# A second load of x for the next pass's norm, and mixer steps beside a pass's first tiles

## The chip, the cores and the metric

The kernel runs on 8 cores of one Trainium2 chip, one program on all of them. The metric is device time in microseconds of the slowest core; the profile is that of core 7. Engines are named as in the trace: PE is TensorE, DVE VectorE, ACT ScalarE, POOL GpSimd, SP SyncE (which issues most transfers).

## The reference, cut to what matters

One layer of a hybrid encoder, in float32. `norm` is a root-mean-square norm over the 1024 channels; the mixers are four recurrences over time.

```python
h = rmsnorm(x, norm_mix_g[l])                       # x / sqrt(mean(x*x) + eps) * g
u = jnp.einsum('btd,dc->btc', h, w_in[l])
...
y_a = rglru_mixer(...); y_b = ssd_mixer(...)         # on slices of u, states carried over time
y_c = gdn_mixer(...);   y_d = s5_mixer(...)
x = x + jnp.einsum('btc,cd->btd', concat(y_a, y_b, y_c, y_d), w_out[l])
x = x + cross_attend(rmsnorm(x, norm_cross_g[l]), mem_k, mem_v, w_cq[l], w_co[l])
x = x + swiglu(rmsnorm(x, norm_ffn_g[l]), w_ffn_gate[l], w_ffn_up[l], w_ffn_down[l])
```

`mem_k` and `mem_v` are made from `rmsnorm(mem_prompt)`.

## The kernel before, in words

**Passes.** Each core works through the whole prompt before its own 256 tokens, because the states need it, and then through a sample of 16 tokens and its own tokens. The columns are cut into passes: pass 0 has 256 columns, passes 1 to 3 have 512, pass 4 has 272. In a pass every tile of 128 outputs of `w_in` is one section `u` (24 matmuls: 8 tile rows of x, three products each, since every float32 is split into a high and a low part, `hh`/`hl` and `whi`/`wlo`). Passes 0 to 3 make 12 such tiles in the order `PREFIX_U` (10 to 13, 2 to 5, 0, 1, 16, 17), pass 4 makes 18 and then two sections `z`. A small product of 12 columns (`zs`) is made side by side with the first tile of a pass ("together", 48 matmuls, three of the one and three of the other for each tile row), and tiles 16 and 17 are made side by side too ("the last pair"). `zt` turns the small product over.

**The norm.** x itself goes into the matmuls, scaled only by the gain; the factor 1/rms (`rstd`) is put on at the eviction. Its sum of squares is made of eight squares by ScalarE (`act_square`, L850 and L854) and seven adds by VectorE (`dve_square`, L1021) into `acc`, then by one matmul with ones in the section `st` (`pe_stats`, L753), a root by ScalarE (L935) and a reciprocal by VectorE (L1158).

**Between passes.** The next pass's x must replace this pass's in `hh` and `hl`, tile row by tile row, as the last pair leaves them (semaphore `h_used`). A `Prep` item does that: SyncE loads a tile row into one of three buffers `ldb` (L1278; the fourth load waits for the first item's low part), ScalarE squares it and copies it to `hh` (L880), VectorE adds the square and makes `hl` (L1031). Items 0 to 6 belong to section 16, item 7 to section 17. After the first pair (zs and tile 10) comes `st`, and only behind it can the banks be evicted: tile 10 is evicted in the section `st`. There are three PSUM banks for all sections, taken in turn (`pe_bank`).

**The mixer.** The recurrences of the prompt run group by group (two chunks of 128 tokens, 21 sections, 20 for a group that follows in the same pass) on the outputs of the pass before. `weave` puts the mixer's sections between the steps of the dense sections on every engine; `PLAN[i]` is how many stand beside section i, made by `spread_over_windows` in proportion to `dense_columns`. Pass 1 carries nine setup sections and one group, passes 2 to 4 two groups each (41 sections), the memory stage (k and v of `mem_prompt`) the last, 67 sections. A window begins behind the section `st` of its pass, so none stands beside the first pair. A group's first section loads its inputs (`sp_inputs`: keys and values `in_q`, then `in_l`, `in_x`, `in_z`) once all tiles of the pass before are stored (`Q_END`), squares the keys (L2031), and forms their norm (root L2046, reciprocal L2686, L2689); the next one begins with transposes of keys (L1421).

**Weights.** `raw` is loaded, ScalarE makes `whi` (L843) and VectorE `wlo` (L1012), two sections ahead; twelve tiles' halves are kept in DRAM (`kept_dram`) and loaded in later passes. SyncE's queue is in program order: weights, kept halves, stores of the section two back (L1287), loads of x.

## Time and profile before

| | |
|---|---|
| time, median of 3 runs | 1512.43 us (1510.5 to 1517.29) |
| profiled execution: span of core 7 | 1506.9 us (its own time is not given; the spans of the cores run from 1485.1 to 1506.9) |
| busy, share of the span | PE 79%, DVE 62%, ACT 38%, POOL 17%, DMA queue 37.5% |
| granted clock, median of each die | 0.881 and 0.881 |
| chain that ended last | PE 38%, DVE 24%, DMA 11%, ACT 11% |
| pass 1, 2, 3, 4, memory stage begin at | 103, 278, 476, 667, 882 us |

The span is the time from the first to the last instruction of the core; the time has the launch and the end around it. Busy shares are means over stages with different limits. In a timeline the number in brackets is the engine's idle time before the instruction, behind it what ended it. PEclk is the clock granted to TensorE, 1.0 being 2.4 GHz.

### The profile page before, as it was taken

The numbers are of one execution on the slowest core, as the hardware profiler recorded it, in microseconds if no ns is written. First come the engines' busy times: TensorE is split into PE (matmuls) and PEld (weight loads), VectorE is DVE, ScalarE is ACT, GpSimd is POOL, SyncE is SP. The second block draws the span as 40 slices with busy tenths as digits, with TensorE's granted clock in tenths as the row PEclk, the third lists the DMA queues.
The fourth block names the chain that finished last, engine by engine and source line by source line (L and its number), as shares of the span: only waits on it lengthen the run. The fifth ranks groups of instructions, "written<-read, shape, count | busy, mean of one in ns | idle before, by whom it ended". The sixth has DMA issues, their size and how long they took to land.

```text
span 1506.9 us, 28066 instructions; the slowest of 8 cores (1485.1 to 1506.9 us)
## 1 busy us (share of the span) xinstructions
PE 1190.3 (79%) x10827; PEld 1031.5 (68%) x10827; DVE 932.2 (62%) x2050; ACT 578.1 (38%) x986; POOL 252.4 (17%) x694
## 2 busy tenths in 40 slices
PE   4756588679897798978888867677676888999994
PEld 3634477458685586766878756566676858999994
DVE  5657376466674666755858548585742636666655
ACT  4431552242513515236154154435232535444342
POOL 3610205003132023230310402223110000000000
PEclk8878799889998899997979878787876989999997
DMA  6682332614135142333512250211136404555552
GB/s 182 191 256 94 122 120 99 209 43 157 67 108 158 73 135 71 118 100 138 170 51 100 73 148 16 75 50 49 51 100 197 154 15 126 163 174 170 167 168 88
DMA packets 82214, 178.77 MB, mean 119 GB/s; under 512 B 12144, under 2 KB 42256, under 8 KB 81696
## 3 DMA queue, kind: packets, MB, share of 16 engines
q1 hardware_dynamic: 81440, 176.41, 37.5%
q8 instruction: 86, 1.41, 0.4%
q10 hardware_dynamic: 640, 0.56, 0.1%
q14 instruction: 48, 0.39, 0.1%
HBM read 145.37 MB, written 31.57 MB: 117 GB/s over the span
## 4 chain that ended last, share of the span: by engine, by line
PE 38%; DVE 24%; DMA 11%; ACT 11%; DVEq 8%; issue 4%; ACTq 2%; POOL 0%; POOLq 0%; SPq 0%
DMA raw_sb<-w 7%; PE banks L437 6%; PE banks L1696 6%; PE banks L438 6%; PE banks L439 5%; DVE wlo_sb L1012 5%; ACT whi_sb L843 4%; DVE uc_sb L1105 3%; PE banks L1421 2%; DMA ldb_sb<-x_t 2%; DVE k_sq_sb L2686 2%; PE banks L1848 2%; DVE rstd_sb L1158 1%; DVEq L1087 1%; PE banks L1798 1%
## 5 line engine op out<-in xcount | busy, mean ns | idle before, releaser
L437 PE MATMUL banks<-hh_sb,whi_sb 128*128 128x272 f32 (+3 forms) x1136 | 406.3, 358 | 75.4 <-DVE wlo_sb L1012 30.8
L438 PE MATMUL banks<-hh_sb,wlo_sb 128*128 128x272 f32 (+3 forms) x1136 | 378.3, 333 | 0.0
L439 PE MATMUL banks<-hl_sb,whi_sb 128*128 128x272 f32 (+3 forms) x1136 | 377.2, 332 | 0.0
L437 PEld LDWEIGHTS banks<-hh_sb,whi_sb 128*128 128x128 f32 x1136 | 233.8, 206 | 105.4 <-issue 39.7
L439 PEld LDWEIGHTS banks<-hl_sb,whi_sb 128*128 128x128 f32 x1136 | 233.7, 206 | 14.0
L1012 DVE TENSOR_TENSOR wlo_sb<-raw_sb,whi_sb 128x1024 fp32r<-128x1024 f32 x136 | 168.6, 1241 | 120.1 <-ACT whi_sb L843 119.3
L438 PEld LDWEIGHTS banks<-hh_sb,wlo_sb 128*128 128x128 f32 x1136 | 234.8, 207 | 9.8
L843 ACT ACTIVATE whi_sb<-raw_sb 128x1024 fp32r<-128x1024 f32 x136 | 142.7, 1051 | 96.4 <-DMA raw_sb<-w 81.8
L1105 DVE SCALAR_TENSOR_TENSOR uc_sb<-ust_sb,par_sb,uc_sb 128x512 f32<-128x512 f32 (+1 forms) x120 | 83.4, 695 | 21.0 <-ACT uc_sb L906 13.2
L920 ACT ACTIVATE uc_sb<-uc_sb 128x512 f32<-128x512 f32 (+2 forms) x44 | 23.6, 537 | 189.2 <-DVE uc_sb L1105 159.6
L437 PE MATMUL banks<-g_hi_sb,whi_sb 128*128 128x272 f32 x176 | 53.4, 303 | 9.6 <-DVE x_sb L1214 5.5
L906 ACT ACTIVATE uc_sb<-ust_sb,par_sb 128x512 f32<-128x512 f32 (+1 forms) x40 | 30.4, 760 | 74.2 <-DVEq L1087 69.2
L1021 DVE TENSOR_TENSOR acc_sb<-acc_sb,sqb_sb 128x512 f32<-128x512 f32 (+3 forms) x63 | 33.0, 524 | 35.5 <-ACT sqb_sb L854 32.0
L1696 PE MATMUL banks<-lg_sb,T_sb 64*64 64x64 f32 x1120 | 46.6, 223 | 8.8 <-DVE lg_sb L2736 8.7
L1696 PEld LDWEIGHTS banks<-lg_sb,T_sb 64*64 64x64 f32 x1120 | 38.8, 136 | 19.7 <-DVE lg_sb L2736 11.8
L439 PE MATMUL banks<-g_lo_sb,whi_sb 128*128 128x272 f32 x176 | 52.2, 296 | 0.0
L438 PE MATMUL banks<-g_hi_sb,wlo_sb 128*128 128x272 f32 x176 | 52.0, 295 | 0.0
L2181 POOL TENSOR_SCALAR tk_sb<-tk_sb 128x16 f32<-128x16 f32 (+1 forms) x8 | 2.5, 307 | 280.3 <-ACTq L2017 280.3
L1696 PEld LDWEIGHTS banks<-lg_sb,dec_sb 64*64 64x64 f32 x1120 | 36.8, 138 | 17.5 <-issue 8.1
L1696 PE MATMUL banks<-lg_sb,dec_sb 64*64 64x64 f32 x1120 | 42.3, 225 | 5.3 <-DVEq L2752 3.3
L1158 DVE RECIPROCAL rstd_sb<-rms_sb 128x512 f32<-128x512 f32 (+4 forms) x9 | 21.0, 2337 | 41.0 <-ACTq L936 40.9
L437 PE MATMUL banks<-hh_sb,ws_hi_sb 128*12 128x512 f32 (+2 forms) x40 | 15.8, 395 | 37.3 <-DVEq L1072 19.6
(492 smaller groups left out, 2411.3 us busy)
## 6 DMA issues: line engine op xcount, KB each, us to landing
raw_sb<-w SPq DMA_DIRECT2D x136, 512.0 KB, 3.7
whi_sb<-kept_dram SPq DMA_DIRECT2D x42, 512.0 KB, 5.1
wlo_sb<-kept_dram SPq DMA_DIRECT2D x42, 512.0 KB, 6.2
uc_dram<-uc_sb SPq DMA_DIRECT2D x36, 256.0 KB, 2.3
in_p_sb<-uc_dram SPq DMA_DIRECT2D x14, 512.0 KB, 5.6
kept_dram<-whi_sb SPq DMA_DIRECT2D x12, 512.0 KB, 5.6
kept_dram<-wlo_sb SPq DMA_DIRECT2D x12, 512.0 KB, 6.6
ldb_sb<-x_t SPq DMA_DIRECT2D x24, 256.0 KB, 4.4
```

What stands on the lines that cost most here:

```text
L437: eng.matmul(out, xh, yh, start=first, stop=False)
L438: eng.matmul(out, xl, yh, start=False, stop=False)
L439: return eng.matmul(out, xh, yl, start=False, stop=last)
L843: eng.activation(whi[n % SPLITS][:, 0:wide], raw[m % RAWS][:, 0:wide], ACT.Copy).then_inc(w_hi_done, 1)
L906: eng.activation(out[:, 0:n], u[:, 0:n], ACT.Identity, scale=wc, bias=b).then_inc(tap_done, 1)
L1012: eng.tensor_tensor(wlo[n % SPLITS][:, 0:wide], raw[m % RAWS][:, 0:wide], whi[n % SPLITS][:, 0:wide].bitcast(F32), ALU.subtract).then_inc( ...
L1021: eng.tensor_tensor(a, a, sqb[:, sq % 2, 0:wide], ALU.add).then_inc(sq_used, 1)
L1105: last = eng.scalar_tensor_tensor(out[:, 0:n], u[:, tap:tap + n], wc, out[:, 0:n], ALU.mult, ALU.add)
L1158: eng.reciprocal(scale[:, 0:s.a + s.b], rms[:, 0:s.a + s.b]).then_inc(rstd_done, 1)
L1421: last = eng.transpose(banks[:, bank, col + j * P:col + j * P + P], src, ident[:])
L1696: last = eng.matmul(banks[r, bank, col + h * 64:col + h * 64 + 64], left(h, r), right(h, r), start=True, stop=True)
L1848: last = eng.matmul(banks[:, 7, o:o + 64], lam_t[:, part, s, :], s5_u[:, :, s * 32:s * 32 + 32], start=True, stop=True)
```

## The change

The next pass's squares no longer come from its `Prep` items. Eight sections of the running pass (from its fifth or, in pass 0, sixth) get a list `stats` with one item each: SyncE loads the tile row of the next pass's x into the same ring `ldb`, ScalarE squares it behind the section's own eviction work, and VectorE adds the square in the section behind. The section `st` with the sum, root and reciprocal stands ahead of the last pair (in pass 4, for the memory's norm, ahead of the two `z` sections). The `Prep` items load x once more and only copy. Pass 0's own norm stays as it is.

Since the factor is there before a pass begins, the first pair is evicted at once (`dve_small`), and mixer sections are planned beside it: `zs` counts as two tiles in `dense_columns`. The inputs of a group are loaded part by part: keys and values wait for the first 4 tiles stored, `in_x` for 8, `in_l` for 10; `in_z` is issued seven sections later and waits for 12.

```diff
+    def ahead(first, at, kind, p, ni):
+        for k in range(KD):
+            secs[first + k].stats = [Prep(kind, p, k, -1, ni)]
+        secs.insert(at, sums(p, ni) if kind == "A" else Sec("st", LAST, MEM, MEM // P, nf=1, ni=ni))
...
-        out = [Sec("zs", p, nf=1, hi=hi, ni=ni), u[0], sums, u[1], Sec("zt", p, nf=1)] + u[2:]
+        out = [Sec("zs", p, nf=1, hi=hi, ni=ni), u[0]] + [sums(p, ni)] * (p == 0) + [u[1], Sec("zt", p, nf=1)] + u[2:]
...
-        out[1:1] = [Sec("st", LAST, MEM, MEM // P, nf=1, ni=ni)]
...
+            ahead(first + (5 if p == 1 else 4), len(secs) - 2, "A", p, n)
...
+    ahead(first + 4, len(secs) - 2, "M", LAST, n)
...
-        at = [i for i in range(first + (0 if SECS[first].kind == "k" else 2), end) if may_follow(i)]
-        if name != "setup" and together(end + 1):
-            at.append(end + 1)
+        at = [i for i in range(first + (2 if name == "setup" else 0), end) if may_follow(i)]
...
-    return dict(u=KD * cols(s.p), k=KD * MEM, v=1.5 * KD * MEM).get(s.kind, 0)
+    return dict(u=KD * cols(s.p), zs=2 * KD * cols(s.p), k=KD * MEM, v=1.5 * KD * MEM).get(s.kind, 0)
...
-    return 1 if i and together(i - 1) else STEPS.get(SECS[i].kind, 1)
+    if i and together(i - 1) or FIRST_OF_H[i] and evicted_at(i) is SECS[i]:
+        return 1
+    return STEPS.get(SECS[i].kind, 1)
...
+            for item in s.stats:
+                eng.wait_ge(ld_loaded[item.ld % LDS], 16 * LD_LOADS[item.ld])
+                act_square(eng, h_source(item), item.ni, item.k, item.sq, h_cols(item))
...
+            for item in SECS[i - 1].stats if i else ():
+                dve_square(eng, item.ni, item.k, item.sq, item.n, h_cols(item))
...
+            if i and SECS[i - 1].kind == "zs" and s.p:
+                dve_small(eng, SECS[i - 1])
...
+                    if last.hi < 0:
+                        eng.wait_ge(sq_done, last.n + 1)
...
+            if i + 1 < len(SECS):
+                sp_tiles(eng, SECS[i + 1].stats)
...
-                sp_inputs(eng, g)
+                sp_inputs(eng, g, (0, 1, 2))
             for n in range(sections_of_mixer(g)):
+                if n == 7 and not begins_early(g):
+                    sp_inputs(eng, g, (3,))
...
-            for name, to, tile, n in (("in_q", K_IN, 10, 4), ("in_l", LRU_IN, 0, 2), ("in_x", X_IN, 2, 4), ("in_z", U_IN, DU, 2)):
+            first = Q_END[PASS_OF[g]] - len(PREFIX_U)
+            for j in which:
+                name, to, tile, n, upto = (("in_q", K_IN, 10, 4, 4), ("in_x", X_IN, 2, 4, 8), ("in_l", LRU_IN, 0, 2, 10),
+                                           ("in_z", U_IN, DU, 2, 12))[j]
+                for slot in range(UCS):
+                    eng.wait_ge(uc_stored[slot], stored(first + upto, slot))
...
-                for slot in range(UCS):
-                    eng.wait_ge(uc_stored[slot], stored(Q_END[PASS_OF[g]], slot))
```

## Rows read from the trace of the kernel before

**Rows 1.** Which stages: busy us of each engine, instructions, granted clock, DMA share

```profile
300.00:470.00 170.00, 146.72 (x1630) 117.21 (x1629) 112.42 (x257) 62.19 (x107) 44.05 (x134) 0.92 0.28 93
...
681.00:860.00 179.00, 151.42 (x1764) 135.93 (x1764) 120.49 (x358) 69.33 (x123) 37.38 (x134) 0.84 0.30 101
```

**Rows 2.** TensorE's timeline, boundary of passes 1 and 2: start, duration, idle before

```profile
256.99 0.76 PE L437 MATMUL banks<-hh_sb,whi_sb 128*128 128x512 f32 x1 [3.15 <-DVE wlo_sb L1012]
...
278.11 0.59 PE L437 MATMUL banks<-hh_sb,ws_hi_sb 128*12 128x512 f32 x1 [5.70 <-DVEq L1072]
...
284.28 0.39 PE L437 MATMUL banks<-hh_sb,whi_sb 128*128 128x512 f32 x1
...
291.68 0.39 PE L439 MATMUL banks<-hl_sb,whi_sb 128*128 128x512 f32 x1
...
298.01 0.77 PE L437 MATMUL banks<-hh_sb,whi_sb 128*128 128x512 f32 x1 [5.08 <-DVEq L1165]
...
310.65 1.97 PE L1421 MATMUL banks<-ident_sb,in_p_sb 128*128 128x128 f32 x8 [4.96 <-DVE in_p_sb L2689]
```

**Rows 3.** VectorE's timeline at the same boundary

```profile
275.73 0.69 DVE L1021 TENSOR_TENSOR acc_sb<-acc_sb,sqb_sb 128x512 f32<-128x512 f32 x1 [0.19 <-issue]
...
277.12 0.69 DVE L1071 TENSOR_TENSOR uc_sb<-banks,rstd_sb 128x512 f32<-128x512 f32 x1
...
293.71 3.35 DVE L1158 RECIPROCAL rstd_sb<-rms_sb 128x512 f32<-128x512 f32 x1 [13.05 <-ACTq L936]
```

**Rows 4.** ScalarE's timeline at the same boundary, the squares of the keys

```profile
299.50 0.61 ACT L2031 ACTIVATE k_sq_sb<-in_p_sb 128x512 f32<-128x512 f32 x1
```

**Rows 5.** VectorE's timeline, last single tiles of passes 2 and 3

```profile
451.79 0.31 DVE L1085 COPY ust_sb<-halo_sb 128x3 f32<-128x3 f32 x1 [2.72 <-PE banks L439]
...
453.60 2.42 DVE L1105 SCALAR_TENSOR_TENSOR uc_sb<-ust_sb,par_sb,uc_sb 128x512 f32<-128x512 f32 x3 [0.53 <-ACT uc_sb L906]
...
646.64 0.31 DVE L1085 COPY ust_sb<-halo_sb 128x3 f32<-128x3 f32 x1 [2.72 <-PE banks L439]
```

**Rows 6.** SyncE's issues at the boundary of passes 1 and 2

```profile
262.96 7.73 SPq L1278 DMA_DIRECT2D ldb_sb<-x_t  x5
...
287.47 1.98 SPq L2979 DMA_DIRECT2D in_p_sb<-uc_dram  x4
```

**Rows 7.** TensorE's timeline: where the other passes begin, and their heads

```profile
103.46 0.58 PE L437 MATMUL banks<-hh_sb,ws_hi_sb 128*12 128x512 f32 x1 [10.36 <-DVEq L1072]
...
181.30 1.71 PE L1421 MATMUL banks<-ident_sb,in_p_sb 128*128 128x128 f32 x8 [4.37 <-DVE in_p_sb L2689]
...
476.11 0.39 PE L437 MATMUL banks<-hh_sb,ws_hi_sb 128*12 128x512 f32 x1 [1.96 <-DVEq L1072]
...
505.92 1.97 PE L1421 MATMUL banks<-ident_sb,in_p_sb 128*128 128x128 f32 x8 [2.04 <-DVE in_p_sb L2689]
...
667.11 0.29 PE L437 MATMUL banks<-hh_sb,ws_hi_sb 128*12 128x272 f32 x1 [1.53 <-DVEq L1072]
...
690.19 1.97 PE L1421 MATMUL banks<-ident_sb,in_p_sb 128*128 128x128 f32 x8 [2.52 <-DVE in_p_sb L2689]
...
899.25 1.54 PE L1421 MATMUL banks<-ident_sb,m_in_q_sb 128*128 128x128 f32 x6 [9.21 <-DMA m_in_q_sb<-uc_dram]
```

**Rows 8.** The key tile in_p between 270 and 320 us: landing of its loads

```profile
DMA to landing us min/median/max: 4.9/5.7/6.4
```

**Rows 9.** VectorE's timeline in pass 0: taps, then the split

```profile
43.68 1.61 DVE L1105 SCALAR_TENSOR_TENSOR uc_sb<-ust_sb,par_sb,uc_sb 128x256 f32<-128x256 f32 x3 [0.31 <-ACT uc_sb L906]
45.21 1.22 DVE L1012 TENSOR_TENSOR wlo_sb<-raw_sb,whi_sb 128x1024 fp32r<-128x1024 f32 x1
```

**Rows 10.** VectorE's timeline in pass 1, the first rotation

```profile
123.06 0.22 DVE L2661 TENSOR_TENSOR bt_sb<-rot_sb 128x64 f32<-128x64 f32 x1
```

**Rows 11.** VectorE's timeline in the memory stage, the norm's reciprocal

```profile
913.25 1.77 DVE L1158 RECIPROCAL rstd_sb<-rms_sb 128x258 f32<-128x258 f32 x1
```

**Rows 12.** ScalarE's timeline between passes 2 and 3

```profile
470.16 0.72 ACT L880 ACTIVATE hh_sb<-ldb_sb,par_sb 128x512 fp32r<-128x512 f32 x1 [4.23 <-PE banks L439]
```

More of the change, by code:

```diff
@@ L197, in spread, with sums @@
             s.preps += items[i * n:(i + 1) * n]
+    def sums(p, ni):
+        return Sec("st", p, norm_cols(p), tiles(p) if p == LAST else 0, nf=1, ni=ni)
+    def ahead(first, at, kind, p, ni):
+        for k in range(KD):
+            secs[first + k].stats = [Prep(kind, p, k, -1, ni)]
+        secs.insert(at, sums(p, ni) if kind == "A" else Sec("st", LAST, MEM, MEM // P, nf=1, ni=ni))
     def stage_a(p, hi, ni):
@@ L202, in stage_a @@
         u = [Sec("u", p, j, i, (("w", WU + j),), 1, hi=hi, ni=ni) for i, j in enumerate(order)]
-        sums = Sec("st", p, norm_cols(p), tiles(p) if p == LAST else 0, nf=1, ni=ni)
-        out = [Sec("zs", p, nf=1, hi=hi, ni=ni), u[0], sums, u[1], Sec("zt", p, nf=1)] + u[2:]
+        out = [Sec("zs", p, nf=1, hi=hi, ni=ni), u[0]] + [sums(p, ni)] * (p == 0) + [u[1], Sec("zt", p, nf=1)] + u[2:]
         if p == LAST:
@@ L265, in schedule @@
         groups = [g for g in range(GN) if PASS_OF[g] == p - 1]
-        windows.append((tuple(groups) if p else "setup", first, len(secs) - 1))
+        windows.append((tuple(groups) if p else "setup", first, len(secs) - (p == LAST)))
     h, n = new_h("M", LAST), new_norm("M", LAST)
+    ahead(first + 4, len(secs) - 2, "M", LAST, n)
+    windows[-1] = windows[-1][:2] + (len(secs) - 1,)
     secs[-1].preps = preps("M", LAST, h, n)
@@ L290, in schedule @@
         s.squares = squares
-        for x in s.preps:
+        for x in s.preps + s.stats:
             if x.kind in "AMY":
                 x.ld, ld = ld, ld + 1
-            if x.kind in "AM":
+            if x.kind in "AM" and (x.hi < 0 or x.hi == 0):
                 x.n, n = n, n + 1
@@ L322 @@
 ST_END = {s.ni: s.f + s.nf for s in SECS if s.kind == "st"}
-LD_PREP = {x.ld: x for s in SECS for x in s.preps if x.ld >= 0}
+LD_PREP = {x.ld: x for s in SECS for x in s.preps + s.stats if x.ld >= 0}
 N_LD = len(LD_PREP)
@@ L330 @@
     SQ_COUNT.update((ni, sq + 1) for ni, k, sq, n in _s.squares if k)
-    SQ_COUNT.update((x.ni, x.sq + 1) for x in _s.preps if x.sq >= 0)
+    SQ_COUNT.update((x.ni, x.sq + 1) for x in _s.preps + _s.stats if x.sq >= 0)
 Q_END = [max(s.q + s.nf for s in SECS if s.kind in ("u", "z") and s.p == p) for p in range(NP)]
@@ L376, in may_follow @@
 def may_follow(i):
-    return SECS[i].kind == "k" or not (SECS[i + 1].kind == "st" or together(i - 1))
+    return SECS[i].kind == "k" or not (SECS[i + 1].kind == "st" and SECS[i + 1].ni == SECS[i].ni or together(i - 1))
 CHUNK_SECTIONS, SCALAR_SECTIONS, PAIR_SECTIONS, N_SETUP = 21, 4, 21, 18
@@ L402, in steps_of @@
         return KD
-    return 1 if i and together(i - 1) else STEPS.get(SECS[i].kind, 1)
+    if i and together(i - 1) or FIRST_OF_H[i] and evicted_at(i) is SECS[i]:
+        return 1
+    return STEPS.get(SECS[i].kind, 1)
 def mixers_after(i, step):
-    return min(PLAN[i], (step + 1) * (PLAN[i] + 1) // steps_of(i))
+    return min(PLAN[i], (step + 1) * (PLAN[i] + 1) // steps_of(i)) if steps_of(i) > 1 else 0
 W_SPLIT, W_KEPT, W_LOAD, KEPT, SEEN = [], [], [], {}, {}
@@ L1147, in dve_second, with dve_small @@
                 dve_norm_tail(eng, SECS[i])
+        def dve_small(eng, small):
+            n, bank = cols(small.p), bank_in(eng, small.f)
+            eng.tensor_tensor(rms[0:N_SMALL, 0:n], bank[0:N_SMALL, 0:n], rstd[0:N_SMALL, small.ni % 2, 0:n], ALU.mult)
+            eng.drain().then_inc(free[small.f % 3], 1)
         def dve_section(eng, i):
@@ L1160, in dve_section @@
                 if SECS[i - 2].kind == "zs":
-                    small = SECS[i - 2]
-                    bank = bank_in(eng, small.f)
-                    eng.tensor_tensor(rms[0:N_SMALL, 0:n], bank[0:N_SMALL, 0:n], scale[0:N_SMALL, 0:n], ALU.mult)
-                    eng.drain().then_inc(free[small.f % 3], 1)
+                    dve_small(eng, SECS[i - 2])
             for item in early_preps(s):
@@ L1265, in sp_tiles @@
                     last = LD_PREP[item.ld - LDS]
-                    eng.wait_ge(hl_done, KD * last.hi + last.k + 1)
+                    if last.hi < 0:
+                        eng.wait_ge(sq_done, last.n + 1)
+                    else:
+                        eng.wait_ge(hl_done, KD * last.hi + last.k + 1)
                 n, t0 = h_cols(item), token_at(PASSES[item.p][0])
```

5 lines of the change are left out of this document (3 added, 2 removed).

## The prediction

> **What bounds the kernel now.** I read the cores first (the table ahead has them): both dies have the same granted clock, so core 7, the slowest, can stand for all. Its span is 1506.9 us. The runs shown have a median of 1512.43 us; the page gives no time of its own for the profiled execution, so I take 1512.4 - 1506.9 = 5.5 us for what lies around a span, and make the sum against the span.
>
> Then the windows by stage [rows 1]. In the stretch between two passes' boundaries TensorE is busy 146.7 of 170 us: the dense columns and the mixer's small matmuls share one in-order queue and fill it, so work moved within a pass gains only the idle time that it covers. In pass 4 it is 151.4 of 179, where the mixer's chain sets more of the pace, and in the memory stage the first input alone is waited for 9.21 us [rows 7].
>
> Then TensorE's timeline at a boundary, which shows what the change is after [rows 2]. Between pass 1 and pass 2 it reads like this: TensorE waits 3.15 us before the last pair of tiles (so the tile before it ended at 253.84), 5.70 us before the first pair of the new pass, 5.08 us before its third tile, and 4.96 us before the first transposes of keys (310.65), which I call the head. The 5.08 us are the wait for the norm: sum, root, then a reciprocal of 3.35 us [rows 3]. The mixer does nothing between its last update, which VectorE makes ahead of the eviction at 277.12 [rows 3], and the squares of the keys at 299.50 [rows 4].
>
> **The change, part by part.** *The norm wait after the first pair* goes, 5.08 us here [rows 2]; what that gives is reckoned below through the heads. With it go the squares and adds from the last pair (an add is 0.69 us [rows 3]).
>
> *The new sum before the last pair.* The eighth square is taken in the section just before it, and its add stands on VectorE behind that tile's eviction and three taps. In pass 2, where nothing is late, the eviction starts at 451.79 as the columns end, and the taps end at 456.02 [rows 5]; the add (0.69) and the sum (about 0.7, half rate) put the last pair at 457.4, 5.7 us later than now. In pass 1 the same reckoning from 256.99 [rows 2] gives 263.0, and in pass 3, whose last tile is evicted from 646.64 and which has a split of weights and short sums beside it [rows 5], 652.8. All eight sections' work is queued ahead of this wait, and behind it on TensorE stands the whole last pair. Also the reciprocal now stands on VectorE ahead of the next pass's low parts.
>
> What hides this? Today the last pair is stretched by the ring of three tiles: SyncE's five loads of x take 7.73 us to issue, each waiting for a low part [rows 6], and the pair's first bank is evicted only at 277.12 [rows 3]. Without adds the pair needs 48 matmuls at 0.231 us ((291.68 - 284.28) / 32 [rows 2]) = 11.1 us, 2.7 us for the half rate after the stop (15 matmuls from 278.11 to 284.28 in 6.17 us instead of 3.5 [rows 2]), 2.1 for three mixer steps, some 2 of waits and 1 for the eviction: 18.9 us. So the new pass begins at 281.9 instead of 278.11 (+3.8), at 476.3 instead of 476.11 (+0.2), and at 671.7 instead of 667.11 (+4.6) [rows 2, 7].
>
> *The mixer beside the first pair.* The key load no longer waits for the whole pass's stores, so SyncE issues it right after the last update and the store of the pair's first tile, some 0.5 us into the new pass, not at 287.47 [rows 6]. It lands 4.9 us later at the earliest [rows 8]. From squares of keys to head are 310.65 - 299.50 = 11.2 us [rows 2, 4], two table loads, a root and a reciprocal of ScalarE and VectorE in series. So the head comes 16.6 us after the pass begins: 298.5 (12.1 earlier), 492.9 (13.0 earlier), 688.3 (1.9 earlier; its pair has 272 columns and ends early today). TensorE waits there for the load and again for the head: it has only two steps, 12 matmuls, to put before it, where 60 stood before. The 48 owed are done later: 11.1 us. In pass 4, 42 matmuls of 272 columns, 0.13 us each, are 5.5. Net: pass 2 -1.0, pass 3 -1.9, pass 4 +3.6.
>
> By the Trainium skill, *DMA: Bandwidth & Descriptors*, in the section on the anatomy of one DMA, a transfer costs about 2 us fixed and the rest is bandwidth. A 512 KB load alone would then need 3.2 us, an estimate from that page; no row here shows in_p that quick (4.9 us at the least [rows 8]), and by the page the three heads would come 1.7 us sooner each, which would put the sum at -16 instead of -11.
>
> *Pass 0.* It carries seven adds of 512 columns (the first square is written in place). There VectorE sets the pace: taps, split of the next weights and eviction follow one another without a gap [rows 9]. So 7 x 0.69 = 4.8 us are added. At its boundary the low parts start behind the reciprocal, +3.4: pass 1 begins at 111.7 instead of 103.46 [rows 7]. Five of the remaining setup steps then stand beside its first pair; VectorE's rotations can begin 4 us into the pass, behind its last low part; today it is 19.6 (123.06 - 103.46 [rows 7, 10]). And the evictions and taps that stand among them today, some 7 us, come behind them. So the head stands 181.30 - 103.46 - 15.6 - 7 = 55.2 us into the pass: at 166.9 instead of 181.30, 14.4 earlier, with 33 matmuls (7.6 us) owed: -6.8.
>
> *The memory stage.* The squares, the adds and the reciprocal (1.77 us [rows 11]) leave it; the mixer's first input there is waited for 9.21 us [rows 7], behind VectorE's low parts and clearing. I take 1.7 us from the adds and 1.8 from the reciprocal: -3.5. The new sum there stands ahead of the z tiles, six sections behind its last add, beside idle ScalarE and VectorE: nothing.
>
> *Within the passes.* The same 41 mixer steps have 288 matmuls beside them instead of 264: 0.14 us more cover per step, at some eight places where TensorE waits, in four passes: -4.8. Against it stand 14 adds of 0.69 us and 14 of about half the columns on VectorE. Bounds: nothing, if all lie where VectorE waits anyway, and 15 us if each delays the mixer. VectorE is busy 66% of such a stretch while TensorE is busy 86% [rows 1], so I take it near the low end: +3. The 40 more loads of x (8.5 MB over 800 us, beside DMA shares of 0.3 [rows 1]) cost nothing; ahead of them in SyncE's queue stand stores of two sections back. Each of them waits for the square three tiles back, and behind it in that queue stand the next section's weight loads, for which ScalarE's split and then TensorE wait; a section lies between. If that cover failed, ScalarE would stand for a landing, some 4 us a section.
>
> Sum: -6.8 - 1.0 - 1.9 + 3.6 - 3.5 - 4.8 + 3 = -11.4. Span 1495.5, time 1501.
>
> **The rivals.** *A: the mixer's chain is the bound everywhere.* Then the owed columns fit into waits, and each head's lead counts whole: 14.4 + 12.1 + 13.0 + 1.9 + 3.5 = 45 us, 1467 us. For it: the waits of 5 us at every head. Against it: 86% of TensorE in mid-pass.
>
> *B: the trade is even.* TensorE is the bound, what leaves the boundary comes back before the last pair and beside the first, and no cover is gained: within 7.5 us of 1512. For it: pass 2 and pass 3 come out at 1 and 2 us in my own working.
>
> *C, slower: the new sum isn't absorbed.* If the lows only start behind the reciprocal and the ring of three loads then takes as long as now, each new pass begins 5.2 + 3.35 = 8.5 us late instead of 0.2 to 4.6. Over three boundaries that is 17 us more, and some 5 in pass 0's: +11 against now, 1523 us. It turns the sum's sign from a mean delay of some 6 us. For it: the ring is what stretches the pair today [rows 6]. Against it: between passes 2 and 3 ScalarE's copy for the sixth low part waited 4.23 us for TensorE's columns and not for a load [rows 12].
>
> **How the numbers follow.** A measurement of this kernel tells about 0.5% (7.5 us) from no change. Mine has 0.45, A (with what lies halfway to it) 0.13, B 0.22, C 0.20. Mine alone is 1492 to 1508, by the add's bounds and 3 us either way in each head's start. The range holds mine, B, most of C and the first third of the way to A: 1484 to 1522. Faster is most of mine, and A; B and the slow end of mine are within; slower is C. Faster by over 0.5%: 0.50, within: 0.29, slower: 0.21.
>
> **What would show it.** A wait of about 5 us before the sum (L753's line) at each pass's end, on the adds; the reciprocal of the norm ahead of the last low parts; no wait on the norm before the third tile; the key load's issue some 0.5 us behind the new pass's first matmul, and two waits of 4 to 6 us inside the first pair. Passes begin 4, 0 and 5 us later. I am wrong if the last pair's stretch is more than 24 us (C), if mid-pass idle of TensorE falls by more than 10 us a pass (A), or if pass 0 grows by much more than 6 us, as it would if the second loads starve the weights' split there.

## The result and the profile after

The changed kernel takes 1527.67 us in the median of four runs (1520.81 to 1533.65) against 1512.37 us of the kernel before. The ratio is 1.0108, 95% interval 1.0079 to 1.0138. It is slower, where the forecast had 1501 us. In two of the four runs one die has a lower granted clock (0.84 and 0.86 beside 0.88), and these are the two longer ones; the other two took 1523.57 and 1520.81 us, so the loss is 10 to 15 us. The profiled execution took 1523.57 us with a span of 1521.8 us, and core 4 is the slowest.

The line numbers are those of the changed kernel: L437 to L439 are now L447 to L449, L753 is L763, L1021 is L1034, L1158 is L1181, L1421 is L1445. The rows of the change are of core 4, unless another is named. First TensorE's timeline at the boundary between passes 1 and 2; it answers to [rows 2].

```profile
269.19 2.08 PE L763 MATMUL banks<-acc_sb,ones_sb 128*128 128x512 f32 x2 [9.23 <-DVE acc_sb L1034]
...
289.20 0.59 PE L447 MATMUL banks<-hh_sb,ws_hi_sb 128*12 128x512 f32 x1 [4.32 <-DVEq L1085]
...
298.05 2.07 PE L1739 MATMUL banks<-k_sq_sb,bones_sb 128*128 128x256 f32 x4 [5.53 <-ACT k_sq_sb L2055]
...
308.54 1.65 PE L1445 MATMUL banks<-ident_sb,in_p_sb 128*128 128x128 f32 x8 [4.35 <-DVE in_p_sb L2713]
```

The norm wait of 5.08 us after the first pair is gone. In its place stands one of 9.23 us ahead of the sum (on all eight cores), and two of 5.53 and 4.35 us inside the first pair. VectorE's timeline shows what the sum waits for, and its reciprocal ahead of the low parts; it answers to [rows 3].

```profile
256.79 0.42 DVE L2784 TENSOR_TENSOR T_sb<-dec_sb,banks 128x256 f32<-128x256 f32 x1 [4.69 <-PE banks L1838]
258.62 1.17 DVE L2793 SCALAR_TENSOR_TENSOR p_gdn_sb<-p_gdn_sb,tsc_sb,banks 64x64 f32<-64x64 f32 x4 [1.41 <-PE banks L1847]
259.91 2.42 DVE L1118 SCALAR_TENSOR_TENSOR uc_sb<-ust_sb,par_sb,uc_sb 128x512 f32<-128x512 f32 x3
262.24 1.22 DVE L1025 TENSOR_TENSOR wlo_sb<-raw_sb,whi_sb 128x1024 fp32r<-128x1024 f32 x1
263.55 0.69 DVE L1034 TENSOR_TENSOR acc_sb<-acc_sb,sqb_sb 128x512 f32<-128x512 f32 x1
...
264.33 0.69 DVE L1099 TENSOR_TENSOR ust_sb<-banks,rstd_sb 128x512 f32<-128x512 f32 x1
...
265.93 2.42 DVE L1118 SCALAR_TENSOR_TENSOR uc_sb<-ust_sb,par_sb,uc_sb 128x512 f32<-128x512 f32 x3 [0.53 <-ACT uc_sb L916]
268.44 0.69 DVE L1034 TENSOR_TENSOR acc_sb<-acc_sb,sqb_sb 128x512 f32<-128x512 f32 x1
272.04 3.35 DVE L1181 RECIPROCAL rstd_sb<-rms_sb 128x512 f32<-128x512 f32 x1 [2.91 <-ACTq L946]
```

TensorE's columns of the last single tile ended at 269.19 - 9.23 = 259.96. VectorE evicts that tile only at 264.33, because it still has the taps of the tile before (the three L1118 operations), a weight split and the seventh add to do. Then eviction, taps and the eighth add follow. So the 9.23 us are 4.4 of backlog and 4.8 of the chain that the forecast had counted.

The backlog is not want of time. Ahead of those taps VectorE stood idle for 4.69 and 1.41 us: in its program order two steps of a mixer update (L2784, L2793) come first, and they wait for matmuls (L1838, L1847) that TensorE makes only in the second half of the last single tile. The kernel before has such a wait (5.12 us) in pass 1 too; at the ends of passes 2 and 3 it has none. After the change they have one, as mixer steps now begin earlier in the pass; in pass 2:

```profile
462.19 0.42 DVE L2784 TENSOR_TENSOR T_sb<-dec_sb,banks 128x256 f32<-128x256 f32 x1 [8.01 <-PE banks L1838]
```

The other sums and passes' begins on TensorE (for [rows 7]), and the first wait for weights in pass 0:

```profile
57.90 0.58 PE L447 MATMUL banks<-hh_sb,whi_sb 128*128 128x256 f32 x1 [8.48 <-DVE wlo_sb L1025]
...
98.96 2.08 PE L763 MATMUL banks<-acc_sb,ones_sb 128*128 128x512 f32 x2 [13.82 <-DVE acc_sb L1034]
...
117.16 0.58 PE L447 MATMUL banks<-hh_sb,ws_hi_sb 128*12 128x512 f32 x1 [8.97 <-DVEq L1085]
...
470.56 2.08 PE L763 MATMUL banks<-acc_sb,ones_sb 128*128 128x512 f32 x2 [6.79 <-DVE acc_sb L1034]
...
488.21 0.39 PE L447 MATMUL banks<-hh_sb,ws_hi_sb 128*12 128x512 f32 x1 [1.53 <-DVEq L1085]
...
671.39 1.29 PE L763 MATMUL banks<-acc_sb,ones_sb 128*128 128x276 f32 x2 [6.27 <-DVE acc_sb L1034]
...
688.99 0.28 PE L447 MATMUL banks<-hh_sb,ws_hi_sb 128*12 128x272 f32 x1 [0.94 <-DVEq L1085]
...
915.64 1.54 PE L1445 MATMUL banks<-ident_sb,m_in_q_sb 128*128 128x128 f32 x6 [5.21 <-DMA m_in_q_sb<-uc_dram]
```

What held up the weights at 57.90 is in ScalarE's timeline. The stats square waits 5.60 us for its second load; behind it stand a table load and the split.

```profile
52.90 0.63 ACT L864 ACTIVATE sqb_sb<-ldb_sb 128x512 f32<-128x512 f32 x1 [5.60 <-DMA ldb_sb<-x_t]
53.55 1.28 ACT L2147 ACT_TABLE_LOAD   x1
...
55.53 1.06 ACT L853 ACTIVATE whi_sb<-raw_sb 128x1024 fp32r<-128x1024 f32 x1 [0.48 <-issue]
```

The first three loads of mixer inputs, in SyncE's issues ([rows 6]; the second and third are `in_x` and `in_l`), ScalarE's squares of the keys ([rows 4]) and the landings between 285 and 320 us ([rows 8]):

```profile
289.44 1.54 SPq L3010 DMA_DIRECT2D in_p_sb<-uc_dram  x3
```

```profile
297.37 0.63 ACT L2055 ACTIVATE k_sq_sb<-in_p_sb 128x512 f32<-128x512 f32 x1 [7.58 <-DMA in_p_sb<-uc_dram]
```

```profile
DMA to landing us min/median/max: 2.8/8.4/9.0
```

The 2.8 us of the last view are the load of `in_z` at 302.89, which stands alone and has half the key load's size (two tiles, 256 KB, against four, 512 KB).

**Where the time went.** In TensorE's timeline the dense matmuls can be counted, 24 to a tile, so the begin of every tile is known on each of the eight cores. The table gives durations, each the median of the eight cores (so a column need not add up exactly); the last row is the median span less the median begin of the memory stage. The columns named e are the experiments below.

| us | before | after | e3 | e4 | e6 | e7 | e9 |
|---|---|---|---|---|---|---|---|
| start to pass 0's last pair | 83.6 | 98.6 | 96.0 | 99.4 | 91.2 | 93.8 | 91.5 |
| that pair | 18.7 | 16.8 | 18.5 | 16.1 | 18.1 | 16.1 | 18.5 |
| pass 1 to its last single tile | 138.9 | 131.2 | 131.6 | 137.2 | 133.1 | 127.9 | 134.3 |
| that tile (and the sum's wait) | 14.8 | 20.9 | 16.0 | 21.1 | 16.2 | 19.8 | 16.2 |
| last pair | 19.1 | 18.5 | 20.5 | 17.8 | 18.7 | 17.0 | 19.2 |
| pass 2 to its last single tile | 157.4 | 159.4 | 160.3 | 155.0 | 161.5 | 158.8 | 156.6 |
| that tile | 13.9 | 21.8 | 16.1 | 20.4 | 16.9 | 19.2 | 17.1 |
| last pair | 21.8 | 17.5 | 22.0 | 19.3 | 18.3 | 17.9 | 20.2 |
| pass 3 to its last single tile | 155.8 | 157.5 | 156.3 | 155.0 | 157.1 | 158.0 | 153.8 |
| that tile | 13.9 | 26.2 | 17.4 | 21.8 | 18.9 | 23.9 | 16.1 |
| last pair | 17.8 | 15.4 | 19.1 | 17.1 | 19.5 | 15.1 | 19.6 |
| pass 4 | 215.9 | 206.1 | 207.3 | 216.7 | 207.1 | 210.8 | 206.4 |
| memory stage and all behind | 624.6 | 621.8 | 619.5 | 619.5 | 618.5 | 616.7 | 618.2 |

Each column is one execution. What a difference must exceed to tell something shows where the program is the same: pass 0's first row lies between 83.6 and 85.6 in the five kernels that leave pass 0 as it was (before, e1, e8, e10, e12), and the last row between 616.7 and 623.0 in the thirteen that have the memory's norm ahead.

Pass 0 grows by 15.0 us. At each later boundary the last single tile grows by 6.1, 7.9 and 12.3 and the pair gives 0.6, 4.3 and 2.4 back. Pass 1 wins 7.7 inside; passes 2 and 3 lose 2.0 and 1.7, about as much as such a comparison can tell. Pass 4's gain of 9.8 comes with a higher clock. The windows of the same core 4, before and then after: the last tiles of pass 3, then pass 4 (columns as in [rows 1]).

```profile
631.20:665.40 34.20, 28.78 (x218) 22.64 (x217) 22.76 (x50) 10.30 (x21) 19.09 (x55) 0.95 0.20 57
665.40:881.40 216.00, 180.25 (x1992) 162.47 (x1992) 135.21 (x383) 85.62 (x151) 37.51 (x134) 0.87 0.35 118
```

```profile
647.30:689.00 41.70, 32.23 (x146) 25.83 (x145) 22.14 (x42) 10.76 (x18) 12.14 (x37) 0.75 0.19 47
689.00:898.00 209.00, 173.28 (x1989) 155.29 (x1990) 136.84 (x389) 87.75 (x156) 39.28 (x134) 0.90 0.40 127
```

The granted clock of the last tiles falls from 0.95 to 0.75, and TensorE is busy 3.4 us longer there, though it has 146 matmuls there in place of 218; in pass 4 it rises from 0.87 to 0.90, and it is busy 7.0 us less. Over the eight cores the medians are 1.00 to 0.75 and 0.86 to 0.92, and busy time goes +5.1 and -10.1 us. The two stretches together take 247.6 us before and 247.7 after.

That is no ground for calling pass 4's gain chance. The nine kernels that have both an early norm and mixer steps beside pass 4's first pair (the change, e1, e2, e3, e5, e6, e9, e11, e12) take 206 to 208 us there, e7 takes 211; the four that lack one of the two (before, e4, e8, e10) take 216 to 219. And e9 keeps the gain with the last tiles at a clock of 0.95: 242.1 us for the two stretches together. So the gain belongs to the change; whether the clock is its cause or goes with it is not shown.

### The profile page after: what moved, and what is told of

Its sections match the earlier page's. It is cut to its first block, busy times and chain, and to the rows that moved or that the text cites. A ratio compares the mean times of both kernels' runs of the same rounds, so it can differ in the third digit from the quotient of the medians.

```text
span 1521.8 us, 28162 instructions; the slowest of 8 cores (1501.2 to 1521.8 us)
## 1 busy us (share of the span) xinstructions
PE 1193.3 (78%) x10827; PEld 1035.4 (68%) x10827; DVE 936.0 (62%) x2050; ACT 574.3 (38%) x982; POOL 248.8 (16%) x694
## 3 DMA queue, kind: packets, MB, share of 16 engines
q8 instruction: 86, 1.41, 0.4%
## 4 chain that ended last, share of the span: by engine, by line
PE 35%; DVE 25%; DMA 13%; ACT 10%; DVEq 8%; issue 5%; ACTq 2%; SPq 1%; POOL 0%; POOLq 0%
DMA raw_sb<-w 7%; PE banks L1720 6%; PE banks L447 6%; DVE wlo_sb L1025 5%; PE banks L448 5%; PE banks L449 5%; ACT whi_sb L853 5%; DVE uc_sb L1118 3%; DMA ldb_sb<-x_t 2%; DMA in_p_sb<-uc_dram 2%; PE banks L1445 2%; DVE k_sq_sb L2710 2%; PE banks L1872 1%; PE banks L1822 1%; DVE acc_sb L1034 1%
## 5 line engine op out<-in xcount | busy, mean ns | idle before, releaser
L447 PE MATMUL banks<-hh_sb,whi_sb 128*128 128x272 f32 (+3 forms) x1136 | 401.9, 354 | 54.0 <-DVE wlo_sb L1025 28.3
L448 PE MATMUL banks<-hh_sb,wlo_sb 128*128 128x272 f32 (+3 forms) x1136 | 374.5, 330 | 0.0
L449 PE MATMUL banks<-hl_sb,whi_sb 128*128 128x272 f32 (+3 forms) x1136 | 373.6, 329 | 0.0
L447 PEld LDWEIGHTS banks<-hh_sb,whi_sb 128*128 128x128 f32 x1136 | 232.2, 204 | 82.0 <-DVE wlo_sb L1025 34.0
L449 PEld LDWEIGHTS banks<-hl_sb,whi_sb 128*128 128x128 f32 x1136 | 230.5, 203 | 13.8
L1118 DVE SCALAR_TENSOR_TENSOR uc_sb<-ust_sb,par_sb,uc_sb 128x512 f32<-128x512 f32 (+1 forms) x120 | 84.0, 700 | 15.7 <-ACT uc_sb L916 8.2
L1720 PE MATMUL banks<-lg_sb,T_sb 64*64 64x64 f32 x1120 | 49.4, 231 | 17.5 <-DVE lg_sb L2760 17.5
L447 PE MATMUL banks<-g_hi_sb,whi_sb 128*128 128x272 f32 x176 | 51.9, 295 | 7.3 <-DVE x_sb L1233 5.6
L449 PE MATMUL banks<-g_lo_sb,whi_sb 128*128 128x272 f32 x176 | 50.9, 289 | 0.0
L1044 DVE SCALAR_TENSOR_TENSOR hl_sb<-ldb_sb,par_sb,hh_sb 128x512 fp32r<-128x512 f32 (+2 forms) x48 | 29.2, 619 | 32.7 <-ACT hh_sb L890 32.1
L1720 PE MATMUL banks<-T_sb,lg_sb 64*64 64x64 f32 x1120 | 48.3, 230 | 0.0
L890 ACT ACTIVATE hh_sb<-ldb_sb,par_sb 128x512 fp32r<-128x512 f32 (+2 forms) x48 | 29.0, 614 | 49.4 <-DMA ldb_sb<-x_t 21.6
L447 PE MATMUL banks<-hh_sb,ws_hi_sb 128*12 128x512 f32 (+2 forms) x40 | 19.0, 475 | 34.6 <-DVE hl_sb L1044 18.8
```

The source lines that it names most:

```text
L447: eng.matmul(out, xh, yh, start=first, stop=False)
L448: eng.matmul(out, xl, yh, start=False, stop=False)
L449: return eng.matmul(out, xh, yl, start=False, stop=last)
L890: eng.activation(hh[:, item.k, 0:n], src, ACT.Copy, scale=h_gain(item.kind, item.k)).then_inc(hh_done, 1)
L1044: eng.scalar_tensor_tensor(low, src, h_gain(item.kind, item.k), high, ALU.mult, ALU.subtract).then_inc(hl_done, 1)
L1118: last = eng.scalar_tensor_tensor(out[:, 0:n], u[:, tap:tap + n], wc, out[:, 0:n], ALU.mult, ALU.add)
```

## The experiments

All were timed in five rounds beside the kernel before. Chips differ by some us, so "as a time" below is the ratio times 1512.4. The change's own ratio rests on four runs; beside 1522 to 1529 us for it, smaller differences are read from the stages.

**e1: pass 1's norm as before.**

```diff
-        out = [..., u[0]] + [sums(p, ni)] * (p == 0) + ...
+        out = [..., u[0]] + [sums(p, ni)] * (p <= 1) + ...
-            ahead(first + (5 if p == 1 else 4), len(secs) - 2, "A", p, n)
+            if p > 1:
+                ahead(first + 4, len(secs) - 2, "A", p, n)
...
-        at = [i for i in range(first + (2 if name == "setup" else 0), end) if may_follow(i)]
+        at = [i for i in range(first + (2 if name == "setup" or 0 in name else 0), end) if may_follow(i)]
...
```

> Pass 1's norm is as in the kernel before: its squares come from the items of the last pair of pass 0, its sum stands behind pass 1's first pair, no mixer step beside that pair. Passes 2 to 4 and the memory's norm stay changed. Theory (three places: pass 0 grows by 13 us through the second loads; each later boundary by 4 to 10 us through the wait before the sum; pass 1 and pass 4 win some 8 to 10 us inside through the earlier head): pass 1 begins at 102 to 104 us instead of 115.5, pass 1 loses its 7.7 us of lead, so the time falls from 1527 to 1519 to 1524. Rival 'what pass 0 loses is absorbed later anyway, the boundaries decide': 1525 to 1530. Rival 'pass 1's lead is worth nothing': 1512 to 1516.

Ratio 1.0090 (1.0056 to 1.0123), as a time 1526. Pass 0's last pair begins at 85.4 us, pass 1 at 104.8. But pass 1 then takes 142.0 us to its last single tile, and its last two stretches 39.8 us against 33.9 before, so pass 2 begins 8.0 us late instead of 11.1. Time and stages fit the first rival: what pass 0 loses comes back behind it, and the start of the memory stage is the same as the change's (889.6 and 889.2 us). Whether pass 1's gain came from its early norm or from the mixer steps beside its first pair, this run, which undoes both, can't tell; without the steps alone (e4) 6.0 of the 7.7 us go, with the norm late and the steps kept (e12, against e9) 4.7.

**e2: squares behind the splits.**

```diff
             act_splits(...)
+            for item in SECS[i - 1].stats if i else ():
+                eng.wait_ge(ld_loaded[item.ld % LDS], 16 * LD_LOADS[item.ld])
+                act_square(...)
             act_second(eng, i - 1)
...
-            for item in s.stats:
...
```

> The change with one move: ScalarE takes a stats square behind the next section's weight splits instead of ahead of them. Nothing is left out. Theory (in pass 0 ScalarE stands for the landing of the second load ahead of the split of the next weights, and VectorE and TensorE behind it): the last pair of pass 0 begins at 88 to 91 us instead of 98.6 (the kernel before: 83.6), time 1515 to 1521. Rival 'the seven adds on VectorE and the half MB more per tile on the queue cost it': the last pair still begins at 96 to 99, time 1525 to 1529. In passes 1 to 4 both expect nothing from it, since kept halves need no split there.

Ratio 1.0067 (1.0042 to 1.0093), 1522.5. Pass 0's last pair begins at 95.8 us: only 2.8 of the 15.0 us. The first tile that was held up now takes 7.1 us instead of 11.1 (5.6 before). The sum's wait there is 13.1 us against 13.6 (medians of the cores), so that is the larger part of the rest. The theory was right on the place and wrong on its size.

**e3: the last add a section earlier.**

```diff
-            secs[first + k].stats = [Prep(kind, p, k, -1, ni)]
+            secs[first + max(k - 1, 0)].stats.append(Prep(kind, p, k, -1, ni))
```

> The change with the first two stats items in one section, so that the last square and add lie a whole section ahead of the sum. Nothing is left out. Theory (the sum's wait on the last adds is a loss of 6 to 8 us at each boundary, most of which does not come back): no wait before the sum above 2 us in passes 1 to 3, the stretch of the last single tile falls from 20.9, 21.8 and 26.2 us by 5 to 8 each, new passes begin 3 to 6 us earlier each, time 1510 to 1518. Rival 'the ring of three loads and the reciprocal set when the new pass can begin': the last pair's stretch grows by what the wait gives up (from 18.5, 17.5, 15.4 to 21 or more), time 1523 to 1528. Rival 'VectorE is late by mixer work and not by the add': the wait moves to the eviction or to the lows, time 1523 to 1528 with the wait named elsewhere.

Ratio 1.0042 (1.0016 to 1.0069), 1519. The sum's waits fall from 13.6, 9.2, 7.0, 6.3 us to 9.7, 4.3, 2.2, 2.0 (medians of the cores). What is left is VectorE's backlog, for the seventh add also stands behind a tile's taps. Part of the gain went into the wait for the pair's first bank, which VectorE evicts behind reciprocal and low parts: at the boundary of passes 1 and 2 it grew from 3.8 to 5.9 us (medians; from 4.6 to 10.2 on single cores). The pairs grow by 2.0, 4.5 and 3.7 us, the tiles ahead shrink by 4.9, 5.7 and 8.8. The first theory and the first rival hold in part.

**e4: no mixer steps beside the first pairs.**

```diff
-        at = [i for i in range(first + (2 if name == "setup" else 0), end) if may_follow(i)]
+        at = [i for i in range(first + (2 if SECS[first].kind == "zs" else 0), end) if may_follow(i)]
```

> The change without mixer steps beside a pass's first pair (windows begin two sections later, as in the kernel before); the early sum and the part-wise input loads stay. Nothing is left out. Theory (the earlier head is worth something only where the mixer's chain sets the pace: pass 1's setup and pass 4): passes 2 and 3 take 157 to 161 us from begin to last single tile as now (159.3 and 157.6), pass 4 goes back from 206 to 214 to 217 and pass 1 from 131 to 136 to 140, time 1538 to 1548. Rival 'the trade is even everywhere, TensorE is the bound': 1524 to 1530, pass 4 stays at 204 to 208.

Ratio 1.0113 (1.0081 to 1.0145), 1529.5, not to be told from the change. Yet the stages differ: pass 1 loses 6.0 us, passes 2 and 3 win 4.4 and 2.5, and last tiles of pass 3 with pass 4 take 255.7 instead of 247.7. So mixer steps beside the first pair pay in passes 1 and 4 and cost in 2 and 3. The time was overestimated, as the stages of passes 2 and 3 were taken to be indifferent.

The run also shows what the idle waits of VectorE cost the sum. At the end of pass 2 the mixer's update no longer stands ahead of the taps, VectorE is ready when the columns end, and the sum waits 5.26 us; by the medians 5.2 us in passes 2 and 3, against 7.0 and 6.3 in the change. Core 4, VectorE's eviction and TensorE's sum:

```profile
463.69 0.17 DVE L1098 COPY ust_sb<-halo_sb 128x3 f32<-128x3 f32 x1 [1.57 <-PE banks L449]
...
468.90 2.08 PE L763 MATMUL banks<-acc_sb,ones_sb 128*128 128x512 f32 x2 [5.26 <-DVE acc_sb L1034]
```

**e5: both moves, e2 and e3.**

> The two moves of the second and third experiment together: the stats square behind the next weight splits, and the first two stats items in one section. Nothing is left out. Theory (they cure different waits: the square ahead of the split in pass 0, and the sum behind the last add at four boundaries): the gains add, the ratio to the kernel before is 0.998 to 1.002 (1509 to 1515 us), pass 0's last pair begins at 91 to 94 us. Rival 'both cure the same wait of pass 0': 1515 to 1518, the last pair of pass 0 begins at 95 to 96.

Ratio 1.0048 (1.0025 to 1.0072), 1520. Pass 0's last pair begins at 92.3, so there the gains add; but the time is no better than e3's alone, and the ratio misses the forecast. The pairs stand at 20.3, 21.3 and 19.9 us.

**e6: the reciprocal behind the low parts.**

```diff
-            if s.kind == "st":
+            if s.kind == "zs" and s.p or s.kind == "st" and not (s.p and NS[s.ni][0] == "A"):
...
                 eng.reciprocal(...)
```

> The kernel of the two moves, and VectorE takes the next pass's reciprocal (3.35 us at 512 columns) in the section of the new pass's first pair instead of ahead of the low parts. Nothing is left out. Theory (the reciprocal holds up the low parts, these the ring of three loads, and these the new pass's begin): the stretch from the last pair's first matmul to the new pass's falls from 20.5, 22.0, 19.1 us by 2 to 4 each, in pass 0 too, and the time is 6 to 12 us below the kernel of the two moves. Rival 'the landing of the reloads alone sets the stretch': it stays within 1 us and so does the time. Rival 'the reciprocal then holds up the keys' norm': passes begin earlier, but the time from begin to last single tile grows by 2 to 4 us each, time within 3 us.

Ratio 1.0014 (0.9996 to 1.0032), 1514.5, 5 us below e5. The pairs shrink from 20.3, 21.3 and 19.9 us to 18.7, 18.3 and 19.5. So the reciprocal did hold up the pairs of passes 1 and 2, where it takes 3.35 us; in pass 3, where it takes 1.9, the gain of 0.4 us shows nothing. The time is a little short of the 6 to 12 us that were expected. Pass 1 pays 3.1 us for it inside (133.1 against 130.0 in e5), as the third of the expectations had it.

**e7: squares and adds of one column.**

```diff
-                act_square(eng, h_source(item), item.ni, item.k, item.sq, h_cols(item))
+                wide = 1 if item.k else h_cols(item)
+                act_square(eng, h_source(item)[:, 0:wide], item.ni, item.k, item.sq, wide)
...
-                dve_square(eng, item.ni, item.k, item.sq, item.n, h_cols(item))
+                dve_square(eng, item.ni, item.k, item.sq, item.n, 1)
```

> The change, with seven of the eight stats squares and all seven adds cut to one column (the sum of squares is left out but for its first term, so the later values are not the reference's); the second loads stay whole and are waited for. It prices the engines' time in the stats. Theory (in mid-pass the adds and squares lie beside slack, in pass 0 they stand in VectorE's chain): pass 0's last pair begins 3 to 5 us earlier than 98.6, passes 2 and 3 take 157 to 160 us from begin to last single tile as now, the wait before the sum shrinks by 1 us, time 1519 to 1525. Rival 'VectorE's adds are the cost of the change': 1508 to 1515, and passes 2 and 3 are 4 us shorter each. Rival 'only the loads count': 1526 to 1530.

Ratio 1.0030 (1.0003 to 1.0056), 1517. That is 12 us (1528.7 - 1516.9) for 35 adds and their squares by the ratios; beside the change's two shorter runs it would be 5, and by the median spans of the two profiled executions it is 17. An add of 0.69 us now takes 0.16:

```profile
L1035 DVE TENSOR_TENSOR acc_sb<-acc_sb,sqb_sb x7: 159/159/160, 56.9 to 94.0; 128x1 f32<-128x1 f32 x7
```

So 21 x 0.53 + 14 x 0.28 = 15 us left VectorE (0.45 us the narrower add), and a good part of them came off the time: 4.8 in pass 0, 3.3 in pass 1, 1.1 to 2.6 at each sum. The first rival was near, though in the middle of passes 2 and 3 the time hardly moves (158.8 and 158.0), and pass 4 takes 4.7 us longer.

**e8 and e10: how much of the change can stay without the early norms.** e8 keeps the memory's norm, the part-wise loads, and mixer steps beside the first pair of passes 1 and 4; e10 is e8 without those steps.

```diff
-        out = [..., u[0]] + [sums(p, ni)] * (p == 0) + ...
+        out = [..., u[0]] + [sums(p, ni)] + ...
-            ahead(first + (5 if p == 1 else 4), len(secs) - 2, "A", p, n)
...
-        at = [i for i in range(first + (2 if name == "setup" else 0), end) if may_follow(i)]
+        at = [i for i in range(first + (2 if SECS[first].kind == "zs" and SECS[first].p not in (1, LAST) else 0), end) if may_follow(i)]
...
```

> The norms of passes 1 to 4 as in the kernel before (squares from the last pair's items, sum behind the first pair, no second loads); of the change there stay the memory's norm ahead, the part-wise input loads, and mixer steps beside the first pair in passes 1 and 4 alone. Nothing is left out. Theory (what the change wins is the earlier head in passes 1 and 4 and the memory's norm, and the head does not need the early norm): pass 0's last pair at 83 to 85 us, boundaries as before, pass 4 takes 206 to 210 instead of 215.9, pass 1 132 to 137 instead of 138.9, time 1494 to 1503. Rival 'without the early norm the mixer steps beside the pair push the sum and the evictions back by what they win': 1508 to 1515, the third tile's wait grows. Rival 'pass 4's lead is lost in the memory stage': 1506 to 1511.

> Of the change only the memory's norm ahead (second loads of the memory's x beside pass 4's tiles, sum ahead of the z tiles) and the part-wise input loads stay; norms of passes 1 to 4 as in the kernel before, no mixer step beside a first pair. Nothing is left out. Theory (the one part of the change that pays, worth 3 to 4 us, as the forecast had it): time 1503 to 1509 on a base of 1512, ratio 0.995 to 0.999, all passes as in the kernel before within 1 us. Rival 'its seven adds and loads in pass 4 cost what it gives': ratio 1.000 to 1.003, pass 4 longer by 3 us.

e8: ratio 0.9975 (0.9954 to 0.9996), 1508.6. Pass 0's last pair begins at 84.3, pass 1 wins 1.6 inside, and last tiles of pass 3 with pass 4 take 248.9, no less than before. Without the early norm the third tile of pass 4 waits longer for it (5.31 us in place of 3.19, core 4), as the first rival had it. e10: ratio 0.9999 (0.9975 to 1.0023). All behind pass 4 is 2.8 us shorter, but pass 4 is 3.3 longer (219.2): so by the stages the memory's adds, squares and loads cost what its early norm gives, as e10's rival had it; the time alone can't tell the two.

**e9: early norms with both moves and the late reciprocal (e6), mixer steps beside the first pair in passes 1 and 4 alone.**

```diff
+        at = [i for i in range(first + (2 if SECS[first].kind == "zs" and SECS[first].p in (0, 2, 3) else 0), end) if may_follow(i)]
```

> The kernel of the sixth experiment (early norms, squares behind the splits, two stats items in the first section, late reciprocal) with mixer steps beside the first pair in passes 1 and 4 alone. Nothing is left out. Theory (in passes 2 and 3 the steps beside the first pair stand before waits for the key load and the keys' norm that nothing covers, and cost 3 to 4 us each; the early norm by itself gives 1 to 2 there): passes 2 and 3 take 153 to 157 us from begin to last single tile instead of 161.5 and 157, time 6 to 10 us below the sixth, ratio to the kernel before 0.993 to 0.998. Rival 'the trade in passes 2 and 3 is even': ratio 1.000 to 1.003.

Ratio 0.9956 (0.9935 to 0.9978), 1505.7: faster than both kernels, 9 us below e6 and inside its expectation. Passes 2 and 3 take 156.6 and 153.8, and the sums there wait 1.6 and 0.7 us, less than e6's 2.2 and 2.0. TensorE at boundary 2 to 3 (core 5), where 6.79 and 1.53 us stood in the change:

```profile
456.98 1.13 PE L763 MATMUL banks<-acc_sb,ones_sb 128*128 128x512 f32 x2 [1.59 <-DVE acc_sb L1034]
...
477.96 0.40 PE L447 MATMUL banks<-hh_sb,ws_hi_sb 128*12 128x512 f32 x1 [2.03 <-DVEq L1085]
```

**e11: the second loads cut to 16 columns.**

```diff
+                if item.hi < 0 and item.ni > 1:
+                    n, src = 16, src[:, 0:16]
                 eng.dma_start(ldb[:, item.ld % LDS, 0:n], src)...
```

> The change, with the second loads of passes 2 to 4 and of the memory cut to 16 columns (the squares then read what the buffer held, so later values are not the reference's); issues, waits, squares and adds stay. It prices the traffic of the second loads (40 loads less 8 of pass 1). Theory (the traffic is beside slack): the time stays within 3 us of the change (1524 to 1530), the key loads still land in 7.5 us or more. Rival 'the second loads slow the keys' and kept halves' landing and so the passes': 1515 to 1521, in_p lands in 5.6 to 6.5 us, passes 2 and 3 shorter by 2 us or more each.

Ratio 1.0076 (1.0047 to 1.0104), 1524; its interval overlaps the change's, so the traffic may be worth 5 us or nothing. The key tile's loads land in 6.5 us instead of 8.0 (median of 14), but passes 2 and 3 stay at 159.3 and 157.2. Nor can the 6.5 be put down to the traffic: with all second loads whole the same median is 6.3 in e2, 6.4 in e3 and 5.7 in e5.

**e12: e9 with pass 1's norm as before** (the edits of e1 on top, the steps beside pass 1's first pair stay).

> The kernel of the ninth experiment, but the norm of pass 1 as in the kernel before (its squares from the last pair's items of pass 0, its sum behind pass 1's first pair; mixer steps stay beside that pair). Nothing is left out. Theory (pass 0 has no room for the early norm: it costs 8 us there and gives 4 to 5 back inside pass 1): pass 0's last pair at 84 to 86 us instead of 91.5, pass 1 takes 137 to 141 to its last single tile instead of 134.3, the time 1 to 4 us below the ninth, ratio 0.992 to 0.996. Rival 'pass 1's setup chain is the bound and takes the lead back whole': ratio 0.996 to 1.000.

Ratio 0.9953 (0.9930 to 0.9976), 1505.3, not to be told from e9. Pass 0's last pair begins at 85.6 and pass 1 takes 139.0, both as the theory had them: 5.9 us less in pass 0, 4.7 more in pass 1. The memory stage begins 3.5 us earlier than in e9, and is itself 4.8 us longer (623.0 and 618.2), though its program is the same. So an early norm of pass 1 gives back most of what it costs; whether the rest is worth 1 to 4 us stays open.

## Why the prediction was wrong, step by step

- **The wait before the sum** was forecast as about 5 us, the chain eviction, taps, add, sum. That chain is right (4.8 us at 264.33 to 269.13). What failed is the assumption that VectorE stands ready when TensorE's columns end. It was taken from [rows 5], where VectorE waits for the columns; after the change it waits before that, for mixer matmuls in the midst of the tile, and the taps of the tile before come late (in pass 1 a split and an add stand behind them as well: 4.4 us). Measured 9.2, 7.0 and 6.3 us; where e4 takes the mixer's update away from there, in passes 2 and 3, the wait is 5.2 us, as forecast.
- **What hides it.** The stretch from sum to new pass, forecast as 18.9, is 19.6, 18.6 and 17.6 (medians of the cores). That was right. But from last single tile to new pass the growth is 5.5, 3.6 and 9.9 us where 3.8, 0.2 and 4.6 were forecast; of the last one 5.1 us are busy time at the lower clock.
- **Pass 0** is the largest miss. The forecast had 4.8 us of adds ahead of the last pair; in e7, with adds and squares cut, that pair begins 4.8 us earlier. It left out the sum's own wait there (13.6 us, which in part replaces 8 us of waiting for weights: that tile takes 19.3 instead of 12.4), and took the load's landing ahead of the split as covered (5.60 us on ScalarE; e2 gives 2.8 us back). Measured +15.0, of which 6.9 us lie in the last single tile and 5.5 in the one that was held up. The text had named starved splits as what would make it wrong.
- **The head.** The key load is issued 0.24 us into the pass (forecast 0.5), and from squares to head are 11.2 us, as forecast. But at the boundary of passes 1 and 2 the load lands 7.9 us after its issue and not 4.9. By the cores' medians the key load of passes 2, 3 and 4 lands in 7.7, 5.9 and 4.9 us; before they were 4.1, 3.9 and 3.9, issued 7 to 11 us into the pass. The second loads are not what holds it: with them cut down (e11) the three are 7.7, 5.8 and 5.0, and without them in passes 1 to 3 (e10) 9.9, 5.8 and 5.2. The load now goes out at the begin of the pass, between the loads and stores of kept halves; which of these holds it was not taken apart. The heads stand 19.1, 17.3 and 16.4 us into passes 2 to 4 (forecast 16.6) and 56.3 in pass 1 (forecast 55.2), by the cores' medians. By the Trainium skill, *DMA: Bandwidth & Descriptors*, section on the anatomy of one DMA, whose figures are for transfers that GpSimd issues, the estimate was 3.2 us for such a load alone. The quickest key load on the profiled core before took 3.85 us (at 483.79, with three more right behind it), and none on core 4 after took less than 5.15.
- **The cover within the passes** was credited with 4.8 us and VectorE's 28 added operations charged with 3. e4 shows the sign: in passes 2 and 3 steps beside the first pair cost 4.4 and 2.5 us. The waits of 5.53 and 4.35 us with nothing beside them are the likely reason, which no run tried by itself. e7 shows the price of the stats: 12 us in all by the ratios, 5 to 17 by the other readings, against 3. (The sum's own term for the cover, 0.14 us at eight places in four passes, is 4.5 and not 4.8.)
- **The memory stage** was credited with 3.5 us and measured 2.8, which is less than this stage differs between runs of one program (616.7 to 623.0). Its first input is waited for 5.3 us in place of 9.6 (medians), but stands as late in the stage, at 17.3 us in place of 17.5. And e10 shows 3.3 us more in pass 4, which the forecast put at nothing.

In a sum of stages, forecast and measured (medians of begins): up to pass 1's last single tile -6.8 and +5.8; from there to pass 2's -1.0 and +6.8; to pass 3's -1.9 and +6.9; to the memory stage +3.6 and -3.0; behind it -3.5 and -2.8. Cover and adds (-4.8 + 3) were spread over all.

**The rivals.** C forecast 1523 us by a last pair of 24 us and more. The time is close, the place is not: no stretch from sum to new pass is over 21.6 us on any core. Still its mechanism is in the kernel, hidden behind the longer wait, and e3 and e6 lay a part of it bare. A is out: pass 1's head comes 20.7 us earlier into the pass, and the pass gains 7.7. B, the even trade, holds nearly for pass 1's norm (e1, e12) and the memory's (e10), not for the whole.

**What stays open.** Pass 3's last tiles grow by 12.3 us, of which 5.1, with the pair behind them, are busy time at a lower clock; why the clock falls there and rises behind was not tried. In e9 pass 0 still is 7.9 us longer; 3.5 of these lie in its last single tile and 1.8 in the one that was held up, and the rest was not taken apart.

## What to carry to other kernels

A sum that is moved ahead of a boundary waits for the engine that makes its parts, with all that this engine still has queued: price it from the end of that engine's backlog, and not from a row in which it stood idle. That backlog can come from idle time: an operation that waits holds up all behind it in the queue, so look where moved steps come to stand as well. When one of two waits in series is cured (sum, then bank), look at the sum of both before calling it a gain. And cover work has to be priced place by place: the same steps beside the first pair paid in two passes and cost time in two.
